# A two-layer decoder step on one core: low-rank layer of the third norm from raw rows, the end rows' copies moved into the key loop, the first key piece with its channel chunks outside

## The diff under test

The product of piece 62 no longer uses hT: POOL scales the weights by the gain once (`wa_g`), PE multiplies them by the raw xT ahead of rinv, and DVE multiplies the result by rinv in `rt`, then adds the part of xxT from its own bank. hT, xxT and the g rows are made in three groups of chunks (0-1, 2-4, 5-7); PE takes each group as it comes. The k rows are made chunk by chunk with their low parts; PE does piece 65 with the chunk loop outside and both output groups inside. The decay matmuls move by a group or two. The last rows' transposes and copies, and SP's wait for them, move from ahead of the key loop to after n = 6, so that SP goes on to piece 70 first. The semaphore `masks` is renamed `pool_out`, with one more step in it.

The loads' table and SP's order:

```
@@ pieces 62 and 63
-              "lo1_ready", 1)
+              "pool_out", 3)
-              "lo1_ready", 2)
+              "lo1_ready", 3)
@@ SP
-            stream(24, 65)
+            stream(24, 71)
             sp.wait_ge(S["end_rows"], 2)
...
-            stream(65, len(pieces) - 5)
+            stream(71, len(pieces) - 5)
```

POOL:

```
-            norm_add(2, tokens(B[7]))
             pool.wait_ge(landed[WA % RING], arrival[WA])
...
             pool.wait_ge(S["ffu_ready"], FC)
+            gain_wa = vec[:, col["norm_mix_g"] + 8:col["norm_mix_g"] + 16]
+            g.tensor_tensor(wa_g, wa, bc(gain_wa, 2, [P, DC, P]), ALU.mult).then_inc(S["pool_out"], 1)
+            norm_add(2, tokens(B[7]))
...
-                            bc(mu_wa, 3, [P, DC, 2, LW]), ALU.mult).then_inc(S["masks"], 1)
+                            bc(mu_wa, 3, [P, DC, 2, LW]), ALU.mult).then_inc(S["pool_out"], 1)
```

ACT, ahead of the loop and in it:

```
-            for hf in range(2):
-                act.wait_ge(S["end_tr"], hf + 1)
-                s_.activation(shrow[:, 512 * hf:512 * hf + 512], banks[4 + hf][0:1 + NB, :], ACT.Copy) \
-                    .then_inc(S["end_rows"], 1)
...
-            act.wait_ge(S["lo1_ready"], 1)
-            s_.activation(lw1, banks[0][0:LW, 0:T], ACT.Tanh).then_inc(S["lo1_done"], 1)
-            s_.activation(la1, banks[0][LW:P, 0:T], ACT.Copy).then_inc(S["lo1_done"], 1)
+            act.wait_ge(S["xx_ready"], 16)
+            s_.activation(lw1, rt[0:LW, :], ACT.Tanh).then_inc(S["lo1_done"], 1)
+            s_.activation(la1, rt[LW:P, :], ACT.Copy).then_inc(S["lo1_done"], 1)
             kv_x_high(0)
...
-                if n < 3:
-                    for m in range(4 * n + 4, 4 * n + 8):
+                if 1 <= n < 4:
+                    for m in range(4 * n, 4 * n + 4):
                         decay_rate(m)
...
+                if n == 6:
+                    for hf in range(2):
+                        act.wait_ge(S["end_tr"], hf + 1)
+                        s_.activation(shrow[:, 512 * hf:512 * hf + 512], banks[4 + hf][0:1 + NB, :], ACT.Copy) \
+                            .then_inc(S["end_rows"], 1)
```

DVE; the lines taken out made all of hT (`norm_dve`), the two copies, all of xxT in four instructions, and then called `mix(0, 5)`, `mix(1, 1)`, `kv_w_low(0)`, `kv_x_low(0)`; GROUPS is ((0, 2), (2, 5), (5, 8)) and XX_AT is (4, 8, 15):

```
+            dve.wait_ge(S["rinv_ready"], 2)
+            for n, (lo, hi) in enumerate(GROUPS):
+                for c in range(lo, hi):
+                    v.scalar_tensor_tensor(out=hT[:, c, :], in0=xT[:, c, :], scalar=vcol("norm_mix_g", 8 + c), in1=rinv[:, :],
+                                           op0=ALU.mult, op1=ALU.mult).then_inc(S["h_ready"], 1)
+                dve.wait_ge(S["h_ready"], DC + hi)
+                if n == 2:
+                    v.tensor_copy(lastc[:, :, 0:1], hT[:, :, NP_ - 1:NP_]).then_inc(S["xx_ready"], 1)
+                    v.tensor_copy(lastc[:, :, 1:1 + NB], hs[:, :, :, NS - 1]).then_inc(S["xx_ready"], 1)
+                v.tensor_tensor(xxT[:, lo:hi, 1:NP_], hT[:, lo:hi, 0:NP_ - 1], hT[:, lo:hi, 1:NP_], ALU.subtract) \
+                    .then_inc(S["xx_ready"], 1)
...
+                dve.wait_ge(S["xx_ready"], XX_AT[n])
+                mix(0, 5, lo, hi)
+                if n == 1:
+                    dve.wait_ge(S["lo1_ready"], 1)
+                    v.tensor_tensor(rt[:, :], banks[0][:, 0:T], rinv[:, :], ALU.mult).then_inc(S["xx_ready"], 1)
+            dve.wait_ge(S["lo1_ready"], 2)
+            v.tensor_tensor(rt[:, :], banks[1][:, 0:T], rt[:, :], ALU.add).then_inc(S["xx_ready"], 1)
             kv_w_low(0)
-            kv_x_low(0)
-            dve.wait_ge(S["lo1_ready"], 2)
+            for c in range(DC + 2):
+                if c < DC:
+                    mix(1, 1, c, c + 1)
+                if c >= 2:
+                    kv_x_low(0, c - 2, c - 1)
+            dve.wait_ge(S["lo1_ready"], 3)
             mix(2, 2)
             kv_w_low(1)
```

PE, from the norm's sum to the end of the low-rank products (the lines taken out are those described above, L2085 to L2120):

```
+            t.matmul(banks[6][:, 0:T], ones[:, :], sq2[:, 0, :], start=True, stop=False, skip_group_check=True)
+            pe.wait_ge(S["pool_out"], 2)
+            pe.wait_ge(S["xt_ready"], 2 * DC + 5)
             for k in range(DC):
+                if k == 2:
+                    pe.wait_ge(S["sq_ready"], 2 * DC)
+                    t.matmul(banks[6][:, 0:T], ones[:, :], sq2[:, DC - 1, :], start=False, stop=True, skip_group_check=True) \
+                        .then_inc(S["norm_sum"], 1)
+                    pe.wait_ge(S["xt_ready"], 3 * DC)
+                mm = t.matmul(banks[0][:, 0:T], wa_g[:, k, :], xT[:, k, :], start=(k == 0), stop=(k == DC - 1),
+                              skip_group_check=True)
+            mm.then_inc(S["lo1_ready"], 1)
...
+            for n, (lo, hi) in enumerate(GROUPS):
+                pe.wait_ge(S["xx_ready"], XX_AT[n])
+                for k in range(lo, hi):
+                    mm = t.matmul(banks[1][:, 0:T], wa_mu[:, k, :], xxT[:, k, :], start=(k == 0), stop=(k == DC - 1))
+                if n == 2:
+                    mm.then_inc(S["lo1_ready"], 1)
+                for k in range(lo, hi):
+                    pe.wait_ge(S["mx_ready"], k + 1)
+                    t.matmul(banks[2][:, 0:T], g1v[:, k, 0:P], m0T[:, k, :], start=(k == 0), stop=(k == DC - 1))
+                    mm = t.matmul(banks[3][0:LG - P, 0:T], g1v[:, k, P:LG], m0T[:, k, :], start=(k == 0), stop=(k == DC - 1))
+            mm.then_inc(S["lo1_ready"], 1)
```

PE, the key loop:

```
+                if n == 0:
+                    for k in range(DC):
+                        pe.wait_ge(S["f_xl"], KV_XL + k + 1)
+                        for j in range(2):
+                            mm = f_product(banks[j], [x[:, k, P * j:P * j + P] for x in w2], (xkH, xkL), k,
+                                           k == 0, k == DC - 1)
...
-                    if n + j < 3:
-                        decay_rate(2 * (n + j) + 2)
-                        decay_rate(2 * (n + j) + 3)
+                    if n == 2:
+                        decay_rate(2 * j + 4)
+                        decay_rate(2 * j + 5)
+                if n == 0:
+                    decay_rate(2)
+                    decay_rate(3)
+                if n == 6:
+                    end_transposes()
```

More of the change, by code:

```diff
@@ L215, in trunk_kernel @@
         wa_mu = view(B[8], DC * P, "p (k n) -> p k n", k=DC)
+        wa_g = view(B[8] + DC * P, DC * P, "p (k n) -> p k n", k=DC)
+        GROUPS, XX_AT = ((0, 2), (2, 5), (5, 8)), (4, 8, 15)
         kkT = tokens(B[1])
@@ L302, in trunk_kernel @@
             v_tr v_evac v_aggr std_ready v_rstd v_norm mix_ready mix_done ao_ready ffg_ready ffu_ready
-            sg_ready hf_ready fd_ready masks end_tr end_rows shift_out xx_ready mx_ready
+            sg_ready hf_ready fd_ready pool_out end_tr end_rows shift_out xx_ready mx_ready
             lo1_ready lo1_done lo2_ready lo2_done kvr_ready kvr_done kk_raw kk_sq kn_ready kn_root kk_chain
@@ L735, in _ @@
             step(g.memset(segm[:, 0:NP_].rearrange("p (n s) -> p n s", s=CH)[:, :, 0:1], 0.0))
[L736 removed]
+            g.memset(segm[:, NP_:T].rearrange("p (n s) -> p n s", s=NS)[:, :, 0:1], 0.0).then_inc(S["pool_out"], 1)
             norm_add(1, tokens(B[2]))
[L738 removed]
             pool.wait_ge(landed[WA % RING], arrival[WA])
@@ L747, in _ @@
             pool.wait_ge(S["rb_ready"], DC)
-            g.tensor_copy(XT, bc(id64, 1, [P, 2 * H, 64]).rearrange("p (i h) t -> p i h t", i=2)).then_inc(S["masks"], 1)
-            pool.wait_ge(S["masks"], 3)
-            g.tensor_copy(XTq[SB], bc(id64[SB, SMP:2 * SMP], 1, [SMP, H, SMP])).then_inc(S["masks"], 1)
+            g.tensor_copy(XT, bc(id64, 1, [P, 2 * H, 64]).rearrange("p (i h) t -> p i h t", i=2)).then_inc(S["pool_out"], 1)
+            pool.wait_ge(S["pool_out"], 4)
+            g.tensor_copy(XTq[SB], bc(id64[SB, SMP:2 * SMP], 1, [SMP, H, SMP])).then_inc(S["pool_out"], 1)
             def key_blocks(p):
@@ L756, in key_blocks @@
                 q_wait(pool, "q_kb", p)
-            pool.wait_ge(S["masks"], 4)
+            pool.wait_ge(S["pool_out"], 5)
             pool.wait_ge(S["bon_ready"], DC)
@@ L1458, in _, with mix @@
             f_down(DC - 1)
-            norm_dve(2, col["norm_mix_g"] + 8, hT)
-            dve.wait_ge(S["h_ready"], 2 * DC)
             hs = hT[:, :, NP_:T].rearrange("p c (b s) -> p c b s", s=NS)
             xs = xxT[:, :, NP_:T].rearrange("p c (b s) -> p c b s", s=NS)
[L1463 to L1469, removed]
             shift = vec[:, col["state_shift"]:col["state_shift"] + 64].rearrange("p (b c) -> p c b", c=DC)
[L1471 to L1475, removed]
+            def mix(n, i, lo=0, hi=DC):
+                for c in range(lo, hi):
                     v.scalar_tensor_tensor(out=mixbuf[n % 2][:, c, :], in0=xxT[:, c, :], scalar=vcol("b_mu", 8 * i + c),
@@ L1482, in kv_w_low, with kv_x_low @@
                                 ALU.subtract).then_inc(S["f_lo"], 1)
-            def kv_x_low(m):
+            def kv_x_low(m, lo=0, hi=DC):
                 raw, high, low = ((m1T, xkH, xkL), (m0T, xvH, xvL))[m]
-                for c in range(DC):
+                for c in range(lo, hi):
                     dve.wait_ge(S["f_xh"], KV_XH + DC * m + c + 1)
```

(55 more changed lines are left out.)

5 lines of the change are left out of this document (3 added, 2 removed).

## What the kernel has to compute

```
h    = rmsnorm(x, norm_mix_g[1])
xx   = h_prev - h                      # previous token's row (or shift state) minus this one
m_i  = h + xx * mu[i]                  # i = r, k, v, w, a, g
wl   = tanh(m_w @ w1) @ w2 (the decay comes from w0 + wl); a = sigmoid(a0 + (m_a @ a1) @ a2) ; g = sigmoid(m_g @ g1) @ g2
k    = m_k @ w_rkv[1] ; v = m_v @ w_rkv[2] ; r = m_r @ w_rkv[0]
```

## The kernel as it stood

| what | us |
|---|---|
| median of 3 runs | 1534.37 (1533.15 to 1534.81) |
| the profiled execution, device time | 1530.17 |
| its span in the trace | 1528.3 |
| PE busy | 1488.1 (97%) |
| DVE busy | 1085.7 (71%) |
| ACT busy | 864.3 (57%) |
| POOL busy | 147.7 (10%) |

### Profiler output for the unedited kernel

How to read it: one execution, slowest core, us unless ns; L and a number is a source line. 1 busy time by engine, 2 the same in 40 slices (tenths; PEclk the granted TensorE clock), 3 DMA queues, 4 the chain that set the end, 5 groups by cost and what they waited for, 6 DMA issues and landing times.

```text
span 1528.3 us, 26559 instructions
## 1 busy us (share of the span) xinstructions
PE 1488.1 (97%) x11509; PEld 1218.2 (80%) x11509; DVE 1085.7 (71%) x1025; ACT 864.3 (57%) x848; POOL 147.7 (10%) x176
## 2 busy tenths in 40 slices
PE   7999999999999989999999999999999999999997
PEld 7999999999889778886767777777777777777774
DVE  4687455554468654212498898888889888888897
ACT  5444444433364423222577777777777777777775
POOL 0066100000100031123410000000000000000020
PEclk9999999999999999989999999999999999999999
DMA  8643575545345020025699999999999999999992
GB/s 258 189 140 83 153 230 164 165 128 152 83 143 184 6 58 4 21 57 174 233 349 386 383 391 384 381 361 383 388 377 382 355 388 387 359 388 364 384 387 95
DMA packets 250270, 378.06 MB, mean 247 GB/s; under 512 B 28169, under 2 KB 142073, under 8 KB 249858
## 3 DMA queue, kind: packets, MB, share of 16 engines
q1 hardware_dynamic: 247874, 370.04, 69.8%
q0 software_dynamic: 2064, 6.18, 1.3%
q10 hardware_dynamic: 208, 0.07, 0.0%
HBM read 368.47 MB, written 7.78 MB: 246 GB/s over the span
## 4 chain that ended last, share of the span: by engine, by line
PE 94%; DVE 2%; issue 1%; ACT 1%; DMA 1%; ACTq 0%; DVEq 0%
PE bank L2617 47%; PE bank L1981 27%; PE bank L2104 3%; PE bank L2278 1%; PE bank L2263 1%; PE bank L2524 1%; PE bank L2549 1%; PE bank L2626 1%; DVE wL L1661 1%; PE bank L2034 1%; PE bank L2463 1%; PE bank L2471 1%; PE bank L2416 0%; PE bank L2325 0%; PE bank L2152 0%
## 5 line engine op out<-in xcount | busy, mean ns | idle before, releaser
L1661 DVE TENSOR_TENSOR wL<-ering,wH 128x2048 fp32r<-128x2048 f32 x263 | 604.1, 2301 | 80.8 <-ACT wH L1130 79.4
L1130 ACT ACTIVATE wH<-ering 128x2048 fp32r<-128x2048 f32 x264 | 505.9, 1917 | 140.6 <-PE bank L2617 140.4
L2617 PE MATMUL bank<-wH,xgH 128*96 128x512 f32 (+1 forms) x768 | 289.6, 377 | 1.0 <-DVE wL L1661 1.0
L2617 PE MATMUL bank<-wH,xgL 128*96 128x512 f32 (+1 forms) x768 | 287.0, 374 | 0.0
L2617 PE MATMUL bank<-wL,xgH 128*96 128x512 f32 (+1 forms) x768 | 286.8, 373 | 0.0
L2617 PEld LDWEIGHTS bank<-wH,xgH 128*96 128x96 f32 x768 | 124.2, 162 | 44.4 <-issue 2.3
L2617 PEld LDWEIGHTS bank<-wH,xgL 128*96 128x96 f32 x768 | 124.1, 162 | 44.0
L2617 PEld LDWEIGHTS bank<-wL,xgH 128*96 128x96 f32 x768 | 124.3, 162 | 41.8
L2617 PE MATMUL bank<-wH,hH 128*96 128x512 f32 x352 | 139.6, 396 | 0.3 <-DVE wL L1661 0.3
L2617 PE MATMUL bank<-wH,hL 128*96 128x512 f32 x352 | 138.3, 393 | 0.0
L2617 PE MATMUL bank<-wL,hH 128*96 128x512 f32 x352 | 137.9, 392 | 0.0
(11 more groups left out here) (451 smaller groups left out, 2576.8 us busy)
## 6 DMA issues: line engine op xcount, KB each, us to landing
ering<-m_w_gate SPq DMA_DIRECT2D x88, 1024.0 KB, 8.8
ering<-m_w_up SPq DMA_DIRECT2D x88, 1024.0 KB, 9.0
ering<-m_w_down SPq DMA_DIRECT2D x88, 1024.0 KB, 8.1
arena<-a_w_in SPq DMA_DIRECT2D x16, 1024.0 KB, 5.7
arena<-b_w_rkv SPq DMA_DIRECT2D x12, 1024.0 KB, 5.2
fring<-f_w_gate SPq DMA_DIRECT2D x11, 1024.0 KB, 5.3
fring<-f_w_up SPq DMA_DIRECT2D x11, 1024.0 KB, 5.4
fring<-f_w_down SPq DMA_DIRECT2D x16, 704.0 KB, 4.7
```

The source lines that it names most:

```text
L1130: s_.activation(wH[:, hslot(g), :], ering[:, eslot(g), :], ACT.Copy).then_inc(S["e_hi"], 1)
L1661: v.tensor_tensor(wL[:, hslot(g), :], ering[:, eslot(g), :], wH[:, hslot(g), :].bitcast(F32), ALU.subtract).then_inc(S["e_lo"], 1)
L2617: mm = t.matmul(dst, lhs[l], rhs[r], start=(start and m == 0), stop=(stop and m == 2), skip_group_check=True)
```

## Timing with the edit

New time over old: 1.0042, so close to no change.

| | median, us | lowest to highest | runs |
|---|---|---|---|
| before | 1528.89 | 1524.98 to 1534.81 | 20 |
| changed | 1534.55 | 1529.78 to 1543.49 | 20 |

The changed kernel is slower: the ratio of the times is 1.0042, 95% interval 1.0028 to 1.0055, some 6.4 us. The medians differ by 5.7. The three runs of the kernel before that were known at first had a median of 1534.37; over 20 runs it is 1528.89. So the absolute time lies within the range given (1533.0 to 1541.3), but not in the forecast's own part of it (1537.2 to 1539.8): the forecast had put +4.4 on a base that was 5.5 too high. What has to be explained is the difference, and that was larger than forecast.

A forecast was written before the change was run, and what follows sets the result against it. The prediction took TensorE's chain, with its wait for piece 68 and VectorE close behind, as the bound; +1.86 late release, +0.87 transposes and +1.7 clock gave +4.4, so 1534.4 becomes 1538.8 us, range 1533.0 to 1541.3.

The forecast's parts named there:

- I take 0.85 for each, +1.7: TensorE at half clock behind the new idle stretches ahead of n = 2 and n = 6: +1.7 us, bounds 0 and 3.5.
- rival 1: Both idle stretches are followed by a full 1.2 GHz stretch, all on matmuls: +6.3 us, 1540.7; chance 0.14.
- Together 2.15 - 2.33 = -0.2: VectorE up to piece 66's low part: finer groups and waits add 2.15 us, a vanished pause saves 2.33.
- the 1.8 that the order gives: Last decay pair after n = 2's second group: 16th decay matmul at 452.6 against 450.74, n = 6 +1.9 us.
- the forecast 443.4: Start of group n = 2 on TensorE, set by piece 66's high part at 441.05 plus its low part's 2.28 us.
- the 3 to 6 named as a sign: Sign in the changed trace: the sums of squared keys come 3 to 6 us later than 492.9.
- TensorE has been idle for 3.8 us: Ahead of n = 2, TensorE finishes early and waits 3.8 us for piece 66, losing what it won.
- They meet; I take nothing: At the sums of squared keys, VectorE behind piece 71 (496.5) and TensorE (496.2) arrive together: 0, bounds 0 and 1.5.
- rival 2: Waits for pieces 66 or 68 are softer, clock holds, n = 6 keeps its time: +0 to +1.5 us; chance 0.20.
- rival 3: TensorE's own work decides, needing piece 66's low part by 439.6: -3.4 us, 1531.0; chance 0.10.
- rival 4: Piece 71's load takes over 2 us longer, VectorE is late for the sums: +4.4 + 2, 1540.8; chance 0.10.

The follow-up runs named there:

- e1: Changed kernel with decay matmuls and their sigmoids back in about their old, earlier places: median 1528.60 us, ratio to before 0.9983.
- e2: Changed kernel with needless float32 matmuls filling TensorE's two waits, ahead of n = 2 and n = 6: median 1533.66 us, ratio to before 1.0022.
- e7: Kernel before with only decay pairs 2 to 7 one group later, on TensorE and ScalarE: median 1531.21 us, ratio to before 1.0027.
- e6: Changed kernel with g1's wide and narrow products in separate runs within each group instead of alternating: one run, 1538.13 us.
- e5: Changed kernel with SP's wait for the last rows two pieces later, so pieces 71 and 72 are issued without it: one run, 1534.27 us.
- e3: Changed kernel with piece 65 done by output groups again, chunks inside: one run, 1533.91 us.
- e4: Changed kernel with piece 66's high part made earlier on ScalarE and its low part earlier on VectorE: one run, 1533.73 us.

## Looking back

### Why the prediction was right, and where its sizes failed

**The mechanism was right.** Later decay matmuls, a later release of piece 68, idle TensorE ahead of n = 2 and n = 6, the clock behind the waits, then an unbroken path to the end: each is in the trace, and e1, e2 and e7 show that it is the cause. The raw product ran from 413.80 to 418.65 at full clock; GpSimd's multiplication took 1.96 from 394.42 on and cost nothing, as GpSimd then stood idle for 6.13 until the squares; the transposes took 0.87.

**The sum was too small: +4.4 against +6.35 in the trace.** Two terms were mis-sized.

1. *"I take 0.85 for each, +1.7"* for the clock. It was 4.97 - 3.39 = 1.58 and 8.16 - 6.4 = 1.76, together 3.3, since the whole of both stretches lay on matmuls. That was rival 1, given a chance of 0.14, whose +6.3 is the difference that was measured; the agreement to a tenth is in part luck, as rival 1 had the second term below 0.8 too small, and the load with the remaining matmuls 0.5 too long. e2 confirms the price from the other side: 2.95. The Trainium skill, "TensorE: Matmul & The Clock Gate", section "Why this matters for your kernels", warns of idle gaps between bursts of matmuls, because the clock then goes back to half. This trace agrees with it behind both waits (granted clock 0.52). A wait can also go without a fall: e6 had 2.50 us ahead of n = 2 and 3.46 for the first group behind it.
2. *"Together 2.15 - 2.33 = -0.2"* for VectorE. Piece 66 came 0.6 later, not 0.2 earlier: without the pause of 2.33, 2.93 was added where the prediction had 2.15, and 0.70 of the 0.78 between them is one wait. The wait for TensorE's third xxT group was 1.15 and not 0.45, as the alternating g1 products took 0.68 and 0.60 instead of 0.49; g1 ended at 433.0 and not 431.5. e6 gives 0.64 back.

With both, the steps add up. The 16th decay matmul was late by 4.2: the 1.8 that the order gives by the prediction's own working, 0.8 as n = 2 started later than the forecast 443.4, and 1.6 of clock. The load and its conversion took 0.23 less than before, so n = 6 was late by 4.0. Then came 1.76 of clock and 0.87 of transposes, less 0.27 over the remaining matmuls: 6.35. That is also beyond the 3 to 6 named as a sign.

**"TensorE has been idle for 3.8 us"** ahead of n = 2 was too much as well: 2.2, since it came to the wait later. The fall came all the same. **"They meet; I take nothing"** for piece 71 and the sums was right: VectorE was ready at 499.85 and TensorE's first sum came out then; the price of that meeting is 0.4 at most, by e5. **Rivals 2, 3 and 4:** n = 6 did not keep its time; TensorE's own work did not decide, as piece 66's low part ended at 444.2 and not by 439.6; piece 71 did not decide.

How much of the difference between executions beside this stretch (the medians of the kernel before were 1528.89, 1530.63 and 1527.59 in three sets of runs) comes from the clock elsewhere was not tried.

### What to carry to other kernels

Before a small product is moved behind another, ask which buffer its last instruction frees, and follow that slot through load and conversion to the next use: here the last four decay matmuls, 1.22 us of work, held a 1 MB load, and through it the matrix engine. Where nothing but matmuls follow a wait that is new on TensorE, the upper price is its length plus the whole slow stretch behind it; the fall may also not come, as e6 shows ahead of n = 2. And work that is won ahead of a wait on another engine's list (here ScalarE's and VectorE's) is waited away until that list itself becomes shorter.

### What the runs showed of the hardware

The length of a wait didn't tell whether the clock fell behind it. After 2.21 us ahead of n = 2 it fell in the changed kernel and in e5 (4.97 for the first group in both); after 2.50 in e6 it did not (3.46). The waits ahead of n = 6 were 2.8 to 3.1 us in the changed kernel, e3, e4, e5, e6 and e7, and a fall came in all six. The 2.16 us at 522.22 in the changed kernel, 515.87 before, brought no fall in either trace, 32 records of matmuls in 8.00 in both; in e3, e4 and e5 the same 32 behind the same wait took 9.69, 9.48 and 9.47.

Float32 products whose stationary operands take turns between 128 and 32 columns took 0.68 and 0.60 each, the same in separate runs 0.52. In the changed kernel's trace the loads of the stationary operands pause for 0.39 to 0.47 us at every change of width; in e6 they do so once on the way to the narrow ones and once on the way back. Whether these pauses are the cause was not tried.
